# Stick-breaking attention on pairs of keys, with one logarithm per pair

## The diff under test

A step now takes a pair of adjacent keys (2m, 2m+1) of 256 keys on each partition, with scores of both in two PSUM banks and one exponential over both (128x2x512). With e0 and e1 the two exponentials, Pool forms F = min(e0, cap) + 1, VectorE G = min(e1, cap) * F, Pool X = G + F = (1+e0)(1+e1), and ScalarE the one logarithm of X. The sums over later pairs are kept in a PSUM bank of their own by two matmuls, ScalarE takes its exponential R, and VectorE forms the weights e0 * R and G * R. The carried sum on VectorE and the two memsets on Pool are gone. Two groups of queries run interleaved all the time, step by step. There are 1152 steps of pairs and 64 of the single first block on a core. V is stored by tokens, so that a key pair can be loaded to one partition, and each head's gated output goes to DRAM and comes back in the output stage. The squares for the norm are added up in f32 on Pool and summed by matmuls in the output stage.

```diff
-    Vs = nc.dram_tensor("Vs", [H, 128, NBK, 128], BF16).ap()
+    Vs = nc.dram_tensor("Vs", [H, TOK, 128], BF16).ap()
+    As = nc.dram_tensor("As", [H, 128, MYT], BF16).ap()
...
-                sp.dma_start(out=Vs.rearrange("h p k d -> p h k d")[:, :, b0:b0 + nb, :],
-                             in_=vst[sl][:, :, :nb, :]).then_inc(s_vst[sl], 16)
+                for bi in range(nb):
+                    sp.dma_start(out=Vs.rearrange("h t d -> t h d")[(b0 + bi) * 128:(b0 + bi + 1) * 128, :, :],
+                                 in_=vst[sl][:, :, bi, :]).then_inc(s_vst[sl], 16)
...
+            NE, NF, NGB, NXB, NL, NR, NW = 6, 2, 5, 2, 3, 3, 3
+            E = [es.enter_context(nc.sbuf_tensor(f"E{i}", [128, 2, 512], F32)) for i in range(NE)]
+            F = [es.enter_context(nc.sbuf_tensor(f"F{i}", [128, 512], F32)) for i in range(NF)]
+            Gb = [es.enter_context(nc.sbuf_tensor(f"Gb{i}", [128, 512], F32)) for i in range(NGB)]
+            X = [es.enter_context(nc.sbuf_tensor(f"X{i}", [128, 512], F32)) for i in range(NXB)]
+            Lb = [es.enter_context(nc.sbuf_tensor(f"Lb{i}", [128, 512], BF16)) for i in range(NL)]
+            R = [es.enter_context(nc.sbuf_tensor(f"R{i}", [128, 512], F32)) for i in range(NR)]
+            Wt = [es.enter_context(nc.sbuf_tensor(f"Wt{i}", [128, 2, 512], BF16)) for i in range(NW)]
+            sqf = [es.enter_context(nc.sbuf_tensor(f"sqf{i}", [128, 512], F32)) for i in range(2)]
+            Z = [es.enter_context(nc.psum_tensor(f"Z{i}", [128, 2, 512], F32)) for i in range(2)]
+            C = [es.enter_context(nc.psum_tensor(f"C{i}", [128, 512], F32)) for i in range(2)]
             O = [es.enter_context(nc.psum_tensor(f"O{i}", [128, 512], F32)) for i in range(2)]
...
+            streams = [[], []]
+            ngroup = [0, 0]
             for h in range(H):
...
+                for q in range(NG // 4):
+                    for st, Gs4 in ((0, (3, 0)), (1, (2, 1))):
+                        for G in (NG - 1 - 4 * q - (3 - Gs4[0]), NG - 1 - 4 * q - (3 - Gs4[1])):
+                            j0 = 4 * G
+                            for sb in range(j0 + 3, -2, -1):
+                                streams[st].append(dict(st=st, h=h, G=G, j0=j0, sb=sb, gn=ngroup[st],
+                                                        col0=max(sb - j0, 0) * 128, diag=sb >= j0,
+                                                        first=sb == j0 + 3, last=sb == -1))
+                            ngroup[st] += 1
+            assert len(streams[0]) == len(streams[1])
...
+            its = [it for two in zip(*streams) for it in two]
...
+                def one_plus(i):
+                    it = its[i]
+                    if it["last"]:
+                        return
+                    c0, pi = it["col0"], npair[i]
+                    if it["diag"]:
+                        pool.wait_ge(s_em, ndiag[i + 1])
+                    else:
+                        pool.wait_ge(s_e, i + 1)
+                    if pi >= NF:
+                        pool.wait_ge(s_g, pi - NF + 1)
+                        pool.wait_ge(s_x, pi - NF + 1)
+                    pool.tensor_scalar(out=F[pi % NF][:, c0:512], in0=E[i % NE][:, 0, c0:512], scalar1=ECAP, scalar2=1.0,
+                                      op0=ALU.min, op1=ALU.add).then_inc(s_f, 1)
+                def product(i):
+                    it = its[i]
+                    if it["last"]:
+                        return
+                    c0, pi = it["col0"], npair[i]
+                    pool.wait_ge(s_g, pi + 1)
+                    if pi >= NXB:
+                        pool.wait_ge(s_l, pair_at[pi - NXB] + 1)
+                    pool.tensor_tensor(out=X[pi % NXB][:, c0:512], in0=Gb[pi % NGB][:, c0:512], in1=F[pi % NF][:, c0:512],
+                                       op=ALU.add).then_inc(s_x, 1)
...
+                for k in range(-3, n + 4):
+                    if 0 <= k + 3 < n:
+                        one_plus(k + 3)
+                    if 0 <= k + 2 < n:
+                        product(k + 2)
...
+                    if sb < 0:
+                        m = pe.matmul(Z[i % 2][:, 0, :], lhsT=KT[hs][:, 0:128], rhs=q, start=True, stop=True,
+                                      skip_group_check=True)
+                    else:
+                        for par in range(2):
+                            k0 = 128 + 256 * sb + par
+                            m = pe.matmul(Z[i % 2][:, par, c0:512], lhsT=KT[hs][:, k0:k0 + 255:2], rhs=q, start=True,
+                                          stop=True, skip_group_check=True)
+                    m.then_inc(s_z, 1)
...
+                    pe.matmul(C[st][:, c0:512], lhsT=trineg, rhs=Lb[i % NL][:, c0:512], start=it["first"], stop=it["last"],
+                              skip_group_check=True).then_inc(s_tri, 1)
...
+                    pe.wait_ge(s_r, i + 1)
+                    pe.matmul(C[st][:, c0:512], lhsT=restneg, rhs=Lb[i % NL][:, c0:512], start=False, stop=False,
+                              skip_group_check=True).then_inc(s_rest, 1)
...
+                        for par in range(2):
+                            m = pe.matmul(O[st][:, c0:512], lhsT=Vh[hs][:, 1 + 2 * sb + par, :],
+                                          rhs=Wt[i % NW][:, par, c0:512], start=it["first"] and par == 0, stop=False,
+                                          skip_group_check=True)
+                    m.then_inc(s_pv, 1)
...
+                for k in range(-5, n + 2):
+                    if 0 <= k - 1 < n:
+                        rest(k - 1)
+                    if 0 <= k + 5 < n:
+                        scores(k + 5)
+                    if 0 <= k - 2 < n:
+                        values(k - 2)
+                    if 0 <= k + 1 < n:
+                        suffix(k + 1)
...
+                        act.activation(out=E[i % NE][:, :, c0:512], in_=Z[i % 2][:, :, c0:512],
+                                       func=AF.Exp).then_inc(s_e, 1)
...
+                    act.wait_ge(s_x, pi + 1)
+                    if it["sb"] == 0:
+                        act.activation(out=Lb[i % NL][:, c0:512], in_=X[pi % NXB][:, c0:512], func=AF.Ln,
+                                       bias=km[:, 2:3], scale=km[:, 1:2]).then_inc(s_l, 1)
+                    else:
+                        act.activation(out=Lb[i % NL][:, c0:512], in_=X[pi % NXB][:, c0:512],
+                                       func=AF.Ln).then_inc(s_l, 1)
...
+                    act.activation(out=R[i % NR][:, c0:512], in_=C[it["st"]][:, c0:512], func=AF.Exp).then_inc(s_r, 1)
...
+                for k in range(-4, n + 3):
+                    if 0 <= k + 4 < n:
+                        expz(k + 4)
+                    if 0 <= k + 1 < n:
+                        logs(k + 1)
+                    if 0 <= k < n:
+                        decay(k)
...
+                        dve.tensor_tensor(out=E[i % NE][:, :, c0:c0 + 128], in0=E[i % NE][:, :, c0:c0 + 128],
+                                          in1=cf[:, :, :], op=ALU.mult).then_inc(s_em, 1)
...
+                    dve.wait_ge(s_f, pi + 1)
+                    if pi >= NGB:
+                        dve.wait_ge(s_w, pair_at[pi - NGB] + 1)
+                    dve.scalar_tensor_tensor(out=Gb[pi % NGB][:, c0:512], in0=E[i % NE][:, 1, c0:512], scalar=ECAP,
+                                             in1=F[pi % NF][:, c0:512], op0=ALU.min, op1=ALU.mult).then_inc(s_g, 1)
...
+                        dve.scalar_tensor_tensor(out=Wt[i % NW][:, 0, c0:512], in0=E[i % NE][:, 0, c0:512], scalar=ECAP,
+                                                 in1=R[i % NR][:, c0:512], op0=ALU.min, op1=ALU.mult)
...
+                    dve.wait_ge(s_g, pi + 1)
+                    dve.tensor_tensor(out=Wt[i % NW][:, 1, c0:512], in0=Gb[pi % NGB][:, c0:512], in1=R[i % NR][:, c0:512],
+                                      op=ALU.mult).then_inc(s_w, 1)
...
+                for k in range(-3, n + 4):
+                    if 0 <= k - 4 < n:
+                        group_end(k - 4)
+                    if 0 <= k + 3 < n:
+                        mask(k + 3)
+                    if 0 <= k - 1 < n:
+                        weight0(k - 1)
+                    if 0 <= k + 3 < n:
+                        second(k + 3)
+                    if 0 <= k - 1 < n:
+                        weight1(k - 1)
...
+                    sp.dma_start(out=la[s][:, :, :],
+                                 in_=As.rearrange("c p t -> p c t")[:, :, j * 128:(j + 1) * 128]).then_inc(s_la[s], 16)
...
-                            m = pe.matmul(YA[s][hh][:, :], lhsT=attg[:, h, j * 128:(j + 1) * 128],
+                            m = pe.matmul(YA[s][hh][:, :], lhsT=la[s][:, h, :],
                                           rhs=Wo[:, h, hh * 512:(hh + 1) * 512], start=h == 0, stop=h == H - 1,
...
+                dve.tensor_copy(out=accb[:, :], in_=acc[:, :]).then_inc(s_accb, 1)
+                dve.wait_ge(s_ssa, 1)
```

(180 more changed lines are left out.)

184 lines of the change are left out of this document (69 added, 115 removed).

## The program it belongs to

```python
def stick_breaking_attention(q, k, v):          # 8 heads of 128, T = 16 + 8192, padded to 65 blocks of 128
    z = jnp.einsum('bhqd,bhkd->bhqk', qi, kh) * scale
    log_beta = jax.nn.log_sigmoid(z)
    log_1m = jnp.where(mask, log_beta - z, 0.0)                 # -log(1 + exp(z))
    suffix = lax.cumsum(log_1m, axis=3, reverse=True) - log_1m  # over later keys
    w = jnp.where(mask, jnp.exp(log_beta + suffix), 0.0)
    return jnp.einsum('bhqk,bhkd->bhqd', w, vh)

def hybrid_layer(h, ...):
    u = rmsnorm(h, pre_g)
    q, k, v, g_att, x_lru, g_lru = jnp.split(u @ w_in, ...)
    att = rmsnorm(stick_breaking_attention(q, k, v), att_out_g) * jax.nn.silu(g_att)
    lru = rmsnorm(rglru_branch(x_lru, ...), lru_out_g) * jax.nn.silu(g_lru)
    return h + rmsnorm(jnp.concatenate([att, lru], axis=-1) @ w_out, post_g)
```

## Where the time went without the edit

| | before |
|---|---|
| time, median of 2 (lowest to highest) | 6045.92 us (6043.96 to 6047.88) |
| the profiled execution's own time | 6074.86 us |
| its span (slowest core) | 6073.8 us |
| busy PE / PEld | 4160.8 (69%) / 1839.0 (30%) |
| busy DVE / ACT / POOL | 2254.2 (37%) / 4689.9 (77%) / 352.6 (6%) |
| mean granted TensorE clock, cores | 0.906 to 0.914 |
| mean DMA rate | 43 GB/s |

### Profiler output for the unedited kernel

One profiled execution on the slowest core, in us unless ns is written; L12 is line 12 of the kernel. 1 busy time (PEld: TensorE's weight loads), 2 busy tenths in 40 slices (PEclk: granted clock), 3 DMA queues, 4 the chain that ended last, 5 costly groups with the idle time before them and its releaser, 6 DMA issues.

```text
span 6073.8 us, 99984 instructions; the slowest of 8 cores (6012.6 to 6073.8 us)
## 1 busy us (share of the span) xinstructions
PE 4160.8 (69%) x19280; PEld 1839.0 (30%) x19280; DVE 2254.2 (37%) x4921; ACT 4689.9 (77%) x9693; POOL 352.6 (6%) x589
## 2 busy tenths in 40 slices
PE   6888884655555546677667776677677676676587
PEld 3455542222222222222222222222222222222233
DVE  2222213666666653333333333333333333333244
ACT  4444435666666659999999999999999999999711
POOL 0000000000001100000000000000000000000133
PEclk8899986677777769999999999999999999999898
DMA  6223223011111120010010010010010010000244
GB/s 190 98 98 105 91 87 104 34 35 35 35 35 35 35 69 29 1 43 1 1 43 1 1 43 1 1 43 1 1 43 1 1 43 1 1 1 1 67 137 130
DMA packets 172414, 262.12 MB, mean 43 GB/s; under 512 B 47040, under 2 KB 126272, under 8 KB 167616
## 3 DMA queue, kind: packets, MB, share of 16 engines
q1 hardware_dynamic: 171840, 255.73, 12.5%
HBM read 179.68 MB, written 76.02 MB: 42 GB/s over the span
## 4 chain that ended last, share of the span: by engine, by line
ACT 40%; PE 29%; issue 20%; DMA 4%; DVE 3%; ACTq 2%; POOL 1%; DVEq 0%; SPq 0%; POOLq 0%
ACT Lb L1190 20%; ACT E L1175 6%; PE Z L1127 4%; PE PV L353 4%; PE O L1148 3%; PE PC L765 2%; PE PK L339 2%; PE Z L1134 2%; PE PK L377 2%; PE PX L758 2%; PE Z L1116 2%; ACT Wt L1199 2%; DVE SL L1237 1%; DMA xtA<-xs 1%; ACT xlb L861 1%
## 5 line engine op out<-in xcount | busy, mean ns | idle before, releaser
L1237 DVE TENSOR_TENSOR SL<-SL,Lb 128x512 bf16<-128x512 bf16 (+3 forms) x2304 | 928.1, 403 | 2079.5 <-ACT Lb L1190 2044.2
L1175 ACT ACTIVATE E<-Z 128x512 f32<-128x512 f32 (+3 forms) x2368 | 1630.2, 688 | 25.5 <-PE Z L1116 18.4
L1190 ACT ACTIVATE Lb<-E 128x512 bf16<-128x512 f32 (+3 forms) x2240 | 1629.3, 727 | 6.1 <-DVE SL L1237 3.4
L1199 ACT ACTIVATE Wt<-Z 128x512 bf16<-128x512 f32 (+3 forms) x2368 | 1623.8, 686 | 6.9 <-PE O L1148 4.8
L1127 PE MATMUL Z<-Lb,cbf_s 128*128 128x512 bf16 (+3 forms) x2368 | 873.7, 369 | 925.5 <-ACT Lb L1190 844.4
L1148 PE MATMUL O<-Wt,Vh 128*128 128x512 bf16 (+3 forms) x2368 | 874.9, 369 | 54.7 <-ACT Wt L1199 14.4
L1116 PE MATMUL Z<-Qh,KT 128*128 128x512 bf16 (+3 forms) x2368 | 879.5, 372 | 17.4 <-DMA Qh<-Qs 17.4
L1134 PE MATMUL Z<-SL,cbf_s 128*128 128x512 bf16 (+3 forms) x2304 | 850.2, 369 | 0.2
L1127 PEld LDWEIGHTS Z<-Lb,cbf_s 128*128 128x128 bf16 x2368 | 227.1, 96 | 1823.9 <-issue 1811.0
L1148 PEld LDWEIGHTS O<-Wt,Vh 128*128 128x128 bf16 x2368 | 230.4, 97 | 448.7 <-issue 400.1
L339 PE MATMUL PK<-uTA,Wb1a 128*128 128x512 bf16 (+1 forms) x1088 | 263.0, 401 | 51.5 <-ACT kst L425 45.3
(11 more groups left out here) (106 smaller groups left out, 4555.1 us busy)
## 6 DMA issues: line engine op xcount, KB each, us to landing
xtA<-xs SPq DMA_DIRECT2D x65, 512.0 KB, 6.8
xtB<-xs SPq DMA_DIRECT2D x65, 512.0 KB, 5.9
KT<-KTs SPq DMA_DIRECT2D x8, 2080.0 KB, 9.9
Vh<-Vs SPq DMA_DIRECT2D x8, 2080.0 KB, 17.6
stgA<-w_in SPq DMA_DIRECT2D x8, 2048.0 KB, 12.7
KTs<-kst SPq DMA_DIRECT2D x16, 1024.0 KB, 4.2
Vs<-vst SPq DMA_DIRECT2D x16, 1024.0 KB, 4.2
xr<-xs SPq DMA_DIRECT2D x32, 512.0 KB, 4.7
```

Of the source, the lines that this page charges most:

```text
L1175: act.activation(out=E[i % 2][:, c0:512], in_=Z[i % NZ][:, c0:512], func=AF.Exp).then_inc(s_e, 1)
L1190: act.activation(out=Lb[i % 3][:, c0:512], in_=E[i % 2][:, c0:512], func=AF.Ln, bias=1.0).then_inc(s_l, 1)
L1199: act.activation(out=Wt[i % 3][:, c0:512], in_=Z[i % NZ][:, c0:512], func=AF.Exp).then_inc(s_w, 1)
L1237: dve.tensor_tensor(out=SL[nxt][:, c0:512], in0=SL[cur][:, c0:512], in1=Lb[i % 3][:, c0:512], op=ALU.add).then_inc(s_sl, 1)
```

## A guess before measuring

Pool and VectorE, excluding each other in attention, were taken to bound the kernel: 1.9 + 1.8 = 3.7 us per pair, about 4.2 with handovers and masks, some 4,400 us in place of 3,500. Forecast 6,950 us, range 6,200 to 7,500.

## Measured

Run time went up by 14.4%.

The changed kernel takes 6937.7 us (median of 11, 6912.13 to 7041.48); the kernel before takes 6071.42 us beside it (median of 10). The ratio is 1.144 with a 95% interval of 1.139 to 1.148: slower, by about 866 us. Some executions of either kernel ran in a slower state, and the ratios and intervals in this document leave those out, the medians do not. The span of the profiled execution is 6905.6 us, 831.8 us more than before. Nearly all of it lies in attention. Its first exponential starts at 2264.4 us before and at 2239.5 us after, and the stage ends near 5,729 us before and 6,537 us after: 3,465 against 4,297 us. The output stage is longer by some 24 us (the attention output is loaded again), and in these two executions the stages ahead of attention are shorter by 25 us.

What follows compares the result with a forecast made beforehand.

Steps and rivals of the forecast that it cites:

- ScalarE sets the pace: Attention before the change: ScalarE is the busiest engine, 2.9 us per pair of blocks; the change brings it to about 2.0 us.
- The minimum-and-add costs Pool 0.65 us: Attention, Pool's first operation per pair: 0.65 us, estimated from 190 ns for one column and 218 ns for 32.
- The sum of two tensors costs Pool 1.17 us: Attention, Pool's second operation per pair: adding two tensors takes half of 2348 ns, 1.17 us.
- Pool and VectorE exclude each other: Attention: Pool waits while VectorE streams f32 pairs from SBUF, so their 1.8 and 1.9 us per pair add.
- 3.7 us per pair, 4.2 us with handovers and masks: Attention: 1.9 + 1.8 = 3.7 us per pair, about 4.2 us with handovers, cross-engine waits and masks; 1056 full pairs, some 4,400 us.
- Pool's term: Attention: Pool's two operations per pair, 0.65 us and 1.17 us, together 1.8 us.
- the contention term: Attention: VectorE's three f32 operations, 1.9 us per pair, added in full to Pool's time.
- The clock of TensorE stays as it is: Whole kernel: the change leaves the clock as it was, with no time added for it.
- Storing and reloading the attention output: Output stage: writing the attention output out and loading it again adds perhaps 20 us.
- The strongest way to the other side: Attention: contention delays only starts, long operations overlap; 2.4 us per pair, 5,060 us in all; faster by over 2% had 0.17.

## Review

### Why the prediction was right or wrong

The forecast was 6,950 us, 79% for slower, and the kernel took 6937.7 us, 1.144 (1.139 to 1.148) times the time before. The number was right; the way to it was right in part, and two errors of about the same size made up for each other. That the forecast came within 13 us is luck.

The main cause of the slowdown: Pool's two f32 operations on 512 columns take longer by themselves than all the work of two key blocks did before. Alone they need 1.92 us (minimum and addition of constants) and 1.26 us (sum of two tensors), with 0.16 us between them; with VectorE's operations cut to one column a pair still took 3.31 us, against 2.98 us before, and the kernel 6500.3 us against 6054.8 us. VectorE's work comes on top: contention makes a pair 3.56 us, Pool's wait for the masks (VectorE's product on the pairs at the diagonal, ahead of Pool's minimum-and-add) grows from 232 to 418 us, and the kernel takes 6937.7 us. With Pool's two cut to one column, the same kernel took 5233.1 us.

Point by point:

- *ScalarE sets the pace before at 2.9 us per pair and would need 2.0 us.* Held. With Pool out of the way a pair took 2.10 us.
- *The minimum-and-add costs Pool 0.65 us.* This step failed. It was drawn from 190 ns for one column and 218 ns for 32, 0.9 ns per column, stretched to 512. It measured 1.92 us with VectorE idle, three times that. With 128 columns it took 0.64 us, so the slope is (1.92 - 0.64)/384 = 3.3 ns per column, and from 0.21 us on one column to 0.64 us on 128 it is (0.64 - 0.21)/127 = 3.4 ns, the same. So the narrow width did not mislead by itself: the two rows are of another operation, a multiplication and an addition of constants. How long that one takes on 512 columns no run shows. With the addition alone, no minimum, it took 1.49 us.
- *The sum of two tensors costs Pool 1.17 us.* Held nearly: 1.26 us. (It was taken as half of 1024 columns, which halves the fixed part too; on one column the sum took 0.19 us.)
- *Pool and VectorE exclude each other.* Right for the sum of two tensors: a VectorE operation on one column took 1.07 us beside it and ended with it, and with the sum alone on Pool a pair took 3.10 us, the 1.26 us and 3 x 0.63 us on end. Wrong for the minimum-and-add: with it alone on Pool a pair took 2.82 us, with four two-tensor operations of VectorE in it, one of them lengthened by 0.40 us and the others not. The Trainium skill, SBUF — State Buffer, "SBUF: two separate sides", gives the shared pair of ports, between a VectorE operation with two inputs in SBUF and a Pool operation that reads SBUF, to whichever starts first, for the whole instruction. The sum of two tensors agrees with it; the minimum-and-add, which also reads SBUF, does not with its 0.40 us out of 1.92 us, and here the measurement decides. The row that the step went by, a one-column Pool operation that took 973 ns on average beside VectorE and 548 ns elsewhere, was a good sign that there is contention, and no measure of how much.
- *So 3.7 us per pair, 4.2 us with handovers and masks.* The full pair took 3.56 us, and the whole stage 4,297 us where 4,400 us were forecast, which is 4.07 us for each of 1056 full pairs; so the 0.5 us for masks and the like held, and 418 us of it are Pool's wait for VectorE's masks. Pool's term was 1.4 us too small (0.65 + 1.17 against 1.92 + 1.26 us), the contention term 1.6 us too large: 1.9 us of VectorE were added in full, where 0.25 us, by which the minimum-and-add is lengthened, were left on Pool's path.
- *The clock of TensorE stays as it is.* Wrong, without consequence in the steady part. The granted clock fell from 0.97 to 0.62 in attention, and a 512-column matmul went from 0.38 to as much as 0.63 us. Pool waits for its own previous instruction there, and for no matmul. What the clock costs where groups begin and end no run shows. When pairs came faster, at 3.29 us with the minimum left out, the same stretch had 0.83.
- *Storing and reloading the attention output adds 20 us.* Held in size: the output stage took about 24 us more. No run takes this part away alone.
- *The strongest way to the other side, contention only at the start and 2.4 us per pair.* It fell with the size of Pool's own work, which no overlap could bring under 3.3 us.

### What to carry to other kernels

Before work moves to an idle engine, price it with a row of the same operation, arithmetic and all, and of about the same width: a multiplication and addition on 1 and 32 columns priced a minimum and addition on 512 at a third of what it took. Then ask whether the two engines meet: a Pool operation on two tensors in SBUF and a VectorE operation on two tensors in SBUF have to be counted one after the other, even when both engines look idle part of the time. A total that comes out right is no proof of its terms; the two runs that empty one engine each are cheap and tell the terms apart.

### What the runs showed of the hardware that was not expected

- Pool's f32 minimum and addition of constants takes 1.92 us for 512 columns (3.3 ns per column), more than its sum of two tensors (1.26 us). One addition of a constant takes 1.49 us. The Trainium skill, GPSIMD Engine Reference, "Performance pitfalls for Q7 kernels", puts a dependent f32 chain at 4 cycles per element, which at the 1.2 GHz of its section "Specifications" is an estimate of 3.3 ns. The slope agrees; no run here shows that such a chain is the reason.
- Contention between Pool and VectorE depends on Pool's operation. Beside the sum of two tensors VectorE stands still for all of its 1.26 us. Beside the minimum-and-add (1.92 us alone) the first VectorE operation is lengthened by 0.40 us, the ones after it not at all, and Pool's own by 0.25 to 0.27 us. The VectorE operation that is running when it starts is not lengthened. Why it stops there is open.
- Work saved on Pool can come back as contention: with the minimum left out Pool's first operation became 0.43 us shorter alone, and the pair only 0.27 us.
